# Gate projection over two tiles at a time, a respaced attention schedule, and Ln/Exp in place of the reciprocal, in a hybrid decoder layer on eight cores

## The diff under test

- z of main tiles is projected for two tiles at once: 256 columns to a matmul, half as many matmuls. The two z buffers become one buffer with a pair index; the sample tile keeps the old form.
- The schedule in B0 and A: transposes stand two pieces apart (in A and for the first tile of a B0 pair), those of the second tile of a pair begin later, and the values follow the scores by three pieces instead of two where a tile has a z.
- The reciprocal of the denominators moves from VectorE to ScalarE as Ln, then Exp with scale -1. FIN is split in three: FIN (sums, VectorE), FINL (Ln and Exp, ScalarE), FINY (product and gate, VectorE), with FINY one piece behind.
- The two row buffers of q, k and v together become one q buffer and three k/v buffers. The rotary of k and of q are separate instructions; the sample rows are stored by one DMA instead of 16.

```diff
+    def z_pair(ta, tb):
+        g = tb["g"]
+        ta["zi"], tb["zi"] = 0, 1
+        for c2 in range(0, g["nqc"], 2):
+            b, u = take_acc()
+            for j in range(2):
+                st = dict(op="Z2", t=tb, ta=ta, c2=c2, h=j, slot=g["z_slot"] + c2 // 4, bank=b, use=u, i=len(pieces))
...
+                if ti >= 3 and len(late) == 2:
+                    z_pair(*late)
...
-        i = t["p"][-1]["i"] + 3
+        second = t["z"] and t["kind"] == "main" and t["zi"]
+        gap = 2 if g["isA"] or t["z"] and not second else 1
+        i = t["p"][-1]["i"] + ((6 if g["isA"] else 5) if second else 3)
...
-            i += 1
+            i += gap
...
-                put(i + b + 2, 0, op="PV", **st)
+                put(i + b + lag, 0, op="PV", **st)
...
+                put(i + len(blocks) + lag - 1, 2.5, op="FINL", t=t, un=un)
+                put(i + len(blocks) + lag, 0.7, op="FINY", t=t, un=un)
...
+                elif op == "Z2":
...
+                    for k in range(16):
+                        mm = e.matmul(p_acc[st["bank"]][:, j * 256:(j + 1) * 256], lhsT=wslot[st["slot"]][:, k, cw * 128:(cw + 1) * 128],
+                                      rhs=xall[:, s0:s0 + 2, k, :], start=(k == 0), stop=(k == 15))
...
+                        op_ = e.activation(out=(zTA if g["isA"] else zTB)[:, :, c2 + j, :],
+                                           in_=p_acc[st["bank"]][:, j * 256:(j + 1) * 256].rearrange("p (a b) -> p a b", a=2),
+                                           func=AF.Silu, bias=bfm[:, b:b + 1])
...
+                elif op == "FINL":
+                    un = st["un"]
+                    e.wait_ge(r_den, un["fs"])
+                    e.activation(out=dsum[:], in_=dsum[:], func=AF.Ln).then_inc(r_ln, 1)
+                    e.wait_ge(r_ln, un["fs"])
+                    e.activation(out=dsum[:], in_=dsum[:], func=AF.Exp, scale=-1.0).then_inc(r_rec, 1)
...
-                e.reciprocal(out=dsum[:], in_=dsum[:]).then_inc(r_rec, 1)
-                e.wait_ge(r_rec, un["fs"])
...
-                        if n >= 2:
-                            e.wait_ge(packed, n - 1)
+                        if n >= 3:
+                            e.wait_ge(packed, n - 2)
...
+                        if st["c0"] == 0 and n:
+                            e.wait_ge(packed, n)
+                    dst = kvf[n % 3][:, 0:st["w"]] if st["what"] == "kv" else qf[:, st["c0"]:st["c0"] + st["w"]]
...
+                    rope(e, t, kv[:, 0:nk], 0, nhk)
+                    if t["full"]:
...
+                        rope(e, t, qf[:, 0:nq], nhk, nh)
...
-                        for s in range(NSAMP):
-                            e.dma_start(out=sst[g["name"]][s, g["C"] - 8:g["C"], :], in_=kv[s * 8:(s + 1) * 8, :]).then_inc(stored[n % 2], 16)
+                        e.dma_start(out=sst[g["name"]][:, g["C"] - 8:g["C"], :], in_=kv).then_inc(stored[n % 3], 16)
```

More of the change, by code:

```diff
@@ L104, in z_pieces @@
             t["z"].append(st)
+    def z_pair(ta, tb):
[5 more added lines that the diff above has]
+                st = dict(op="Z2", t=tb, ta=ta, c2=c2, h=j, slot=g["z_slot"] + c2 // 4, bank=b, use=u, i=len(pieces))
+                pieces.append(st)
+            ta["z"].append(st)
+            tb["z"].append(st)
     for g, kv, q, z in zip(GROUPS, (0, 2, 0, 4), (1, 3, 1, 2), (None, None, 5, 0)):
@@ L116, in make_plan @@
                 late.append(t)
-                if g["name"] == "B0":
+                if g["name"] == "B0" and ti == 1 or g["isA"] and ti == 3:
                     z_pieces(late.pop(0))
[L119 to L125, removed]
+                if ti >= 3 and len(late) == 2:
+                    z_pair(*late)
+                    late = []
+        assert not late
         g["end_piece"] = len(pieces)
@@ L167, in make_plan @@
             un = dict(no=count["unit"], t=t, hf=hf, first_u=count["u"])
+            un["z"] = t["z"] if not g["isA"] else (t["z"][hf:hf + 1] if t["kind"] == "samp" else t["z"][2 * hf:2 * hf + 2])
+            lag = 3 if t["z"] else 2
+            if un["z"]:
+                i = max(i, un["z"][-1]["i"] - 3)
             count["unit"] += 1
@@ L173, in make_plan @@
                 put(i + b, 2, op="QK", **st)
-                put(i + b + 2, 0, op="PV", **st)
+                put(i + b + lag, 0, op="PV", **st)
                 kv_user[kt["kv"]] = st["u"]
             un["last_u"] = st["u"]
-            put(i + len(blocks) + 1, 0.5, op="FIN", t=t, un=un)
+            put(i + len(blocks) + lag - 1, 0.5, op="FIN", t=t, un=un)
+            if t["kind"] == "main" and g["name"] in ("B0", "A"):
+                put(i + len(blocks) + lag - 1, 2.5, op="FINL", t=t, un=un)
+                put(i + len(blocks) + lag, 0.7, op="FINY", t=t, un=un)
             t["qk_end"] = i + len(blocks) - 1
@@ L335, in build_program @@
         sampNA, sampDA = sb("sampNA", [128, 8, 128], F32, R5), sb("sampDA", [128, 8, 128], F32, R5 + 4096)
-        zTA = [sb(f"zTA{i}", [128, 8, 128], BF16, R5 + 8192 + 2048 * i) for i in range(2)]
+        zTA = sb("zTA", [128, 2, 8, 128], BF16, R5 + 8192)
         ytile = [sb(f"ytile{i}", [128, 4, 128], BF16, R5 + 12288 + 1024 * i) for i in range(2)]
@@ L344, in build_program @@
         R6 = nxt()
-        xT = [sb(f"xT{i}", [128, 16, 128], BF16, R6 + 4096 * i) for i in range(4)]
-        qkv = [sb(f"qkv{i}", [128, 1280], F32, nxt()) for i in range(2)]
+        xall = sb("xT", [128, 4, 16, 128], BF16, R6)
+        xT = [xall[:, i] for i in range(4)]
+        qf = sb("qf", [128, 1024], F32, nxt())
+        kvf = [sb(f"kvf{i}", [128, 512], F32, nxt()) for i in range(3)]
         rt = [sb(f"rt{i}", [128, 18, 2, 8], F32, nxt()) for i in range(2)]
@@ L360, in build_program @@
         dsum = sb("dsum", [128, 512], F32, nxt())
-        zTB = [sb(f"zTB{i}", [128, 4, 128], BF16, nxt()) for i in range(2)]
+        zTB = sb("zTB", [128, 2, 4, 128], BF16, nxt())
         zTsB = sb("zTsB", [128, 4, 128], BF16, nxt())
@@ L416, in build_program @@
         y_out = sems("y_out", 8)
-        n_st, n_cb, n_w, n_ys, n_fa, n_fd, n_fs, n_y, n_c = [0, 0], [0] * 4, [0] * 6, [0, 0], 0, 0, 0, 0, 0
-        w_use = {"b2kv": 1, "b2q": 1}
+        n_st, n_cb, n_w, n_ys, n_fa, n_fd, n_fs, n_y, n_c = [0, 0, 0], [0] * 4, [0] * 6, [0, 0], 0, 0, 0, 0, 0
+        w_use, y_last = {"b2kv": 1, "b2q": 1}, 0
         n_w[0] = n_w[1] = 1
@@ L426, in build_program @@
                 st["store"] = NSAMP if t["kind"] == "samp" else int(t["kind"] == "main" and t["col0"] >= CH - g["pst_rows"])
-                n_st[t["n"] % 2] += st["store"]
-                t["stored"] = n_st[t["n"] % 2]
+                n_st[t["n"] % 3] += st["store"] > 0
+                t["stored"] = n_st[t["n"] % 3]
             elif st["op"] == "CL":
@@ L442, in build_program @@
                     n_fs += 1
-                    n_y += 1
                     un["fs"] = n_fs
[L445 to L448, removed]
+                    un["y_before"] = y_last
+            elif st["op"] == "FINY":
+                un = st["un"]
+                n_y += 1
+                un["y"] = t["y_last"] = y_last = n_y
+                if g["isA"] and un["hf"] == 1:
+                    n_ys[t["fi"] % 2] += 1
+                    un["ys"] = n_ys[t["fi"] % 2]
             elif st["op"] == "SFIN":
@@ L521, in pe_attention @@
                                           rhs=xT[n % 4][:, k, :], start=(k == 0), stop=(k == 15))
+                    if st["h"] == 1:
+                        mm.then_inc(acc_full[st["bank"]], 1)
+                elif op == "Z2":
+                    if st["h"] == 0 and st["use"]:
+                        e.wait_ge(acc_free[st["bank"]], st["use"])
+                    j, cw, s0 = st["h"], (st["c2"] + st["h"]) % 4, st["ta"]["n"] % 4
+                    for k in range(16):
+                        mm = e.matmul(p_acc[st["bank"]][:, j * 256:(j + 1) * 256], lhsT=wslot[st["slot"]][:, k, cw * 128:(cw + 1) * 128],
+                                      rhs=xall[:, s0:s0 + 2, k, :], start=(k == 0), stop=(k == 15))
                     if st["h"] == 1:
@@ L690, in act_attention @@
                 g, n = t["g"], t["n"]
-                if op in ("P", "Z"):
+                if op in ("P", "Z", "Z2"):
                     piece = st["i"]
@@ L702, in act_attention @@
                     c4 = st["c4"]
[L703 to L709, removed]
+                    dst = zTsA if g["isA"] else zTsB
                     for j in range(4):
@@ L713, in act_attention @@
                                            bias=bfm[:, b:b + 1])
+                    op_.then_inc(acc_free[st["bank"]], 1)
+                elif op == "Z2" and st["h"] == 1:
+                    e.wait_ge(acc_full[st["bank"]], st["use"] + 1)
+                    c2 = st["c2"]
+                    old = tiles[n - 2]
+                    if old["kind"] == "main" and old["g"] is g:
+                        e.wait_ge(y_done, old["units"][c2 // 4]["y"])
+                    for j in range(2):
```

(75 more changed lines are left out.)

30 lines of the change are left out of this document (10 added, 20 removed).

## What the kernel has to compute

```python
h = x @ w_in + b_in       # split: qa,ka,va,za | (q,k,v) x 3 groups | zb, ga, gb
q, k = rope(q), rope(k)   # the first 16 of each head's 64 dims
oa = banded_attention(qa, ka, va, window 128, sink in the denominator)   # 16 q heads, 2 kv heads
ob = combine over (window, dilation) (128,1) = B0, (512,4) = B1, (2048,16) = B2   # 8 q, 4 kv heads
ya, yb = oa * silu(za), ob * silu(zb)
m = sigmoid(ga) * (ya @ w_br_a) + sigmoid(gb) * (yb @ w_br_b)
y = layernorm(alpha * x + m @ w_out) * ln_g + ln_b
```

## The kernel as it stood

| | before |
|---|---|
| median of 3 runs | 2245.11 us |
| profiled execution, its own time | 2247.43 us |
| its span | 2245.6 us |
| TensorE busy | 1961.1 us (87%) |
| VectorE busy | 898.7 us (40%) |
| ScalarE busy | 599.3 us (27%) |
| GpSimd busy | 563.1 us (25%) |
| spans of the eight cores | 2210.6 to 2245.6 us |
| mean granted clock of TensorE | 0.944 to 0.955 |

### One profiled run, no edit

One profiled execution on the slowest core, in us unless ns is written; L12 is line 12 of the kernel. 1 busy time (PEld: TensorE's weight loads), 2 busy tenths in 40 slices (PEclk: granted clock), 3 DMA queues, 4 the chain that ended last, 5 costly groups with the idle time before them and its releaser, 6 DMA issues.

```text
span 2245.6 us, 37016 instructions; the slowest of 8 cores (2210.6 to 2245.6 us)
## 1 busy us (share of the span) xinstructions
PE 1961.1 (87%) x13702; PEld 1011.6 (45%) x13702; DVE 898.7 (40%) x1372; ACT 599.3 (27%) x840; POOL 563.1 (25%) x848
## 2 busy tenths in 40 slices
PE   4899979986778776888888769999999999989996
PEld 1344434444444343555555434544445445444442
DVE  0344535552545553566566641111111111106654
ACT  0233322222323331454444331111111111101211
POOL 3444434441223223121111101111111111103433
PEclk9999989997989888999999989999999999999998
DMA  9888799789785469555454396444544423395731
GB/s 162 152 152 155 144 154 153 144 131 190 164 173 134 97 124 184 154 139 138 112 138 118 92 248 169 96 97 92 118 92 88 103 57 63 53 231 183 279 104 75
DMA packets 73470, 306.09 MB, mean 136 GB/s; under 512 B 21968, under 2 KB 33104, under 8 KB 62160
## 3 DMA queue, kind: packets, MB, share of 16 engines
q0 software_dynamic: 29664, 122.48, 33.6%
q10 hardware_dynamic: 3584, 89.27, 14.7%
q1 hardware_dynamic: 40048, 91.99, 12.8%
HBM read 383.82 MB, written 131.60 MB: 230 GB/s over the span
## 4 chain that ended last, share of the span: by engine, by line
PE 65%; DMA 13%; DVE 9%; issue 5%; ACT 3%; POOL 3%; SPq 1%; DVEq 0%; POOLq 0%; ACTq 0%
PE p_acc L507 17%; PE p_ga L624 10%; PE p_gb L629 10%; PE p_o L664 7%; PE p_ma L640 5%; PE p_acc L520 5%; DMA cbk<-ck_b 4%; PE p_mb L645 3%; DVE dsum L911 2%; PE p_ot L565 2%; DVE dsum L921 2%; DMA w<-w_b2q 2%; DMA pst_b<-qkv 1%; PE p_tr L535 1%; DMA xg<-xs 1%
## 5 line engine op out<-in xcount | busy, mean ns | idle before, releaser
L507 PE MATMUL p_acc<-w,xT 128*128 128x512 bf16 (+1 forms) x2800 | 669.5, 387 | 45.2 <-DMA w<-w_b2kv 21.2
L507 PEld LDWEIGHTS p_acc<-w,xT 128*128 128x128 bf16 x2800 | 265.0, 102 | 335.8 <-issue 125.1
L957 DVE TENSOR_TENSOR tA<-p_ma,sa 128x512 f32<-128x512 f32 (+1 forms) x80 | 48.9, 612 | 548.0 <-PE p_ma L640 522.2
L624 PE MATMUL p_ga<-xg,wch 128*128 128x512 bf16 (+1 forms) x1280 | 252.0, 350 | 5.6 <-DMA xg<-xs 5.6
L629 PE MATMUL p_gb<-xg,wch 128*128 128x512 bf16 (+1 forms) x1280 | 248.4, 347 | 0.0
L664 PE MATMUL p_o<-wo,mT 128*128 128x512 bf16 x1088 | 238.7, 383 | 7.7 <-DVE hs L969 6.7
L740 ACT ACTIVATE PT<-p_st 128x1024 bf16<-128x1024 f32 x165 | 168.8, 1023 | 255.9 <-PE p_st L549 147.0
L520 PE MATMUL p_acc<-xT,w 128*128 128x128 bf16 x3264 | 214.7, 228 | 13.5 <-DVE qkv L811 13.5
L520 PEld LDWEIGHTS p_acc<-xT,w 128*128 128x128 bf16 x3264 | 199.4, 103 | 28.4 <-issue 26.6
L1035 POOL TENSOR_TENSOR rt<-qkv,cs_sb 128x192 f32<-128x192 f32 (+3 forms) x90 | 53.3, 592 | 587.5 <-DVE qkv L811 586.9
L825 DVE TENSOR_TENSOR PT<-PT,maskt 128x1024 bf16<-128x1024 bf16 x165 | 121.9, 744 | 180.9 <-ACT PT L740 180.7
(11 more groups left out here) (106 smaller groups left out, 2023.9 us busy)
## 6 DMA issues: line engine op xcount, KB each, us to landing
sst_b<-cache_b ACTq DMA_DIRECT2D x64, 1020.0 KB, 7.5
xT<-xt POOLq DMA_DIRECT2D x73, 512.0 KB, 7.8
wch<-wch POOLq DMA_DIRECT2D x16, 1408.0 KB, 12.4
hs<-xo SPq DMA_DIRECT2D x17, 1024.0 KB, 7.9
y<-hs SPq DMA_DIRECT2D x17, 1024.0 KB, 4.3
cbk<-ck_b POOLq DMA_DIRECT2D x16, 1024.0 KB, 12.9
sst_b<-cache_b ACTq DMA_DIRECT2D x16, 1008.0 KB, 8.3
xs<-xT SPq DMA_DIRECT2D x17, 512.0 KB, 9.0
```

The lines of the kernel that those rows point to most:

```text
L507: mm = e.matmul(p_acc[st["bank"]][:, 0:st["w"]], lhsT=xT[n % 4][:, k, :], rhs=wslot[st["slot"]][:, k, 0:st["w"]], start=(k == 0), stop=(k ...
L624: mm = e.matmul(pg[s][0][:, 0:nn], lhsT=w[:, k, :], rhs=x[:, :, k, :], start=(k == 0), stop=(k == 15))
```

## On the chip

The kernel now needs 3.0% less time.

| | before | after |
|---|---|---|
| median | 2244.72 us | 2178.27 us |
| ratio, with its 95% interval | | 0.9704 [0.9685, 0.9723] |
| profiled execution, its own time | 2247.43 us | 2179.12 us |
| its span | 2245.6 us (core 6) | 2177.3 us (core 2) |
| TensorE / VectorE busy | 1961.1 / 898.7 us | 1932.5 / 745.7 us |

The account below looks back on a forecast made before the run. TensorE's column stream was the floor in B0 and A, but handovers between projection and attention filled the rest. Gains of 30, 10 and 10 us, less 5 for DMA, took 2245 to 2200 us, range 2160 to 2240.

Parts of the forecast that it names:

- its terms beside the reciprocals: In B0 and A: 10 us from wider z matmuls, 10 us from wider spacing, less 5 us for DMA.
- The reciprocals: Projection and attention of B0 and A: 48 VectorE reciprocals, 90 us on the chain of waits, a third (30 us) gained.
- The price on ScalarE: In B0 and A: Ln and Exp cost about 0.60 us each, like an eviction of the same size, 58 us in all.
- The two tables: ScalarE, B0 and A: if Ln and Exp lie apart, 48 units add two 1.28 us loads each, 123 us.
- the strongest way to the other side: B0 and A: added ScalarE table loads delay exponentials and values while the q buffer holds projection banks; about 2260 us.
- The width of z: z projection in B0 and A: 3072 matmuls become 1536 of twice the columns; only weight-load extra goes, about 10 us.
- The spacing: Attention in B0 and A: wider spacing takes 15 us of TensorE's 47.6 us transpose waits, 10 after overlap.
- Row buffers and stores: B1 and B2: only the row ring changes there, so nothing was taken off.
- Time that meets the DMA again: B0 and A: time won meets the remaining cache loads (70 us of chain) and B0's DMA share again; 5 us off.

## Review

### Why the prediction was right, and where its sum was wrong

**The outcome.** Forecast were 2200 us, 2160 to 2240, a gain of 45 us, with 0.50 on faster by over 2%; measured are 2178.27 us and a ratio of 0.9704 [0.9685, 0.9723], 66 us. The time fell for two main reasons, worth about the same. Moving the reciprocal of the denominators from VectorE to ScalarE as Ln and Exp is worth 33 us: the old kernel with this (and the gate one piece later) took 0.9853 of its time, and the changed kernel with the reciprocal put back on VectorE 0.9853 as well. The other half, 33 us, came with the pairing of tiles, and of that 29 us by the order of the pieces alone, z for two tiles in a run behind both projections (0.9863 to 0.9734, with matmuls and Silu as narrow as before; 20 to 38 us by the intervals). The forecast was right in its class and range, and in part by luck: its terms beside the reciprocals came to 15 us, of which the runs show none where it put them, and the order of the pieces, worth about twice that, stood in no term.

**The reciprocals: right in size, and in the main in mechanism.** The prediction took 90 us of reciprocals from the chain of waits and a third of that, 30 us, as the gain, since other releasers end close behind. Measured are 33 us; the third itself was a guess without a working. It said that while a reciprocal runs VectorE masks no scores, frees no projection bank and copies no keys. The price on ScalarE was foreseen at 0.60 us an instruction and is 0.62 and 0.63 us. With the reciprocal put back in the changed kernel, TensorE waits 23.8 and 10.9 us for sums and masks of the sample attention held up on VectorE; in the changed kernel 6.6 and 0.5 us. With Ln and Exp put in the old kernel, the waits for projection banks fell from 31 to 20 us (mean over the cores, 490 to 1320 us). Two of the named ways brought nothing there: the waits for masked scores stayed at 16 us, and those for the copy of the keys rose from 15 to 30 us, as the gate, one piece later, stands right ahead of it. And not all of the 33 us are waits: these fell by 20 us in all, and TensorE's busy time in A fell by 12 us, at a granted clock of 0.96 in place of 0.93. No run separates the clock's share, and the prediction had no term for it.

**The two tables: the strongest way to the other side didn't come.** It needed Ln and Exp in different tables, and two loads more to each of 48 units. Ln had a load ahead of it 6 times in the changed kernel, and Exp behind Ln none. The Trainium skill, page "ScalarE: Activation LUTs", section "Table sets: the hidden batching unit", names a set that has both exp and ln; the trace agrees. In the old kernel with Ln/Exp alone Ln was preceded by 30 loads in 48 units, yet the loads on ScalarE between 490 and 1320 us (one core) were 99, and 98 before: a Silu in between asks for a load anyway, and it only falls to Ln rather than to the next exponential.

**The width of z: the step that failed.** The prediction divided busy time by matmuls, 66 ns for 128 columns, took the stream for unchanged and only what the weight loads add for what can go, and expected 10 us. With every wide matmul split in two narrow ones that load the same weights twice, the changed kernel takes 0.9710 [0.9695, 0.9724] in place of 0.9704: nothing. A piece of 32 narrow matmuls lasts 1.95 us and one of 16 wide ones 1.91 us, and there are 96 of them, so 4 us could be had at most. The 66 ns also counted matmuls at the lower clock: in the old kernel's B0 some of these pieces last 3.57 us and most 1.95 us. A single piece at full clock shows the price. The Trainium skill, page "TensorE: Matmul & The Clock Gate", part "What happens when you issue a matmul", puts the fixed share of a matmul behind another at about 2.5 ns. The trace agrees: 1.95 us less one matmul's 0.22 us over the 31 others is 56 ns, 2.5 ns over the 53.3 ns that 128 columns take at 2.4 GHz.

**The spacing: also failed.** Transposes two pieces apart and values three pieces behind the scores were given 10 us, out of 47.6 us of waits ahead of transposes. With the old spacing put back the changed kernel took 0.9691 [0.9674, 0.9707] of the old time, no more than with the new. The waits ahead of transposes were not even fewer with the new spacing: 29.5 us as the mean over the cores, against 23.5 with the old. The waits only move. With the new spacing the values wait less for masked scores (3.0 against 21.6 us), transposes and scores less for the queries' copy (1.5 against 27.5) and projections less for k and v to leave their bank (0 against 10.2); but the scores wait longer for the exponentials ahead of them (38.0 against 13.0), and the waits for keys (22.6 against 10.6) and cache loads (51 against 42) are longer. In all they are 146 us against 145.

**What was left out: the order of the pieces.** The prediction treated the pairing as a matter of matmul width and said nothing of when z comes. That order, put alone into the kernel with Ln/Exp and the new row buffers, took the mean wait of TensorE for the copy of the keys, over eight cores from 490 to 1320 us, from 29.6 to 10.2 us, and all its waits there from 173 to 153 us, while the first gate matmul came 26 us earlier. TensorE's own busy time up to the gates fell as well, from 618 to 608 us for the same work, with the granted clock in B0 at 0.90 in place of 0.88 (means over the cores). The waits for keys come from the order of the lists, as the kernels and a timeline show: with one tile at a time VectorE has the key copy of the next B0 tile in the same piece as the gate, behind it, and the gate waits for Ln and Exp, which ScalarE has behind four Silu and two table loads. With z in a run the copy stands two pieces ahead of the gate or two behind it. The first half of the change had itself made these waits longer, from 15 to 30 us. That the order of the pieces gave the time is shown by the run; that it did so mainly by way of the key copy is read from waits and lists, and no run moved the copy alone. Wide Silu, two of 471 ns in place of four of 368 ns to a bank, may add 7 us (0.9691 against 0.9724 with the old spacing); the two intervals just touch.

**Row buffers and stores: nothing to be measured, and no term in the sum.** One q buffer, three k/v buffers and one store in place of 16 gave no time on top of Ln and Exp (0.9863 [0.9827, 0.9898] against 0.9853 [0.9836, 0.9871]). A stop of 18.4 us at the start of A looked like a gain to be had. It went, and three waits for the gate's weights, 24.6 us together and 16.8 us the longest, stood in its place. Whether they help once the tiles are paired wasn't tried. The prediction gave them nothing in B1 and B2 and no term in B0 and A.

**Time that meets the DMA again.** Taken off were 5 us. The waits for the loads of sample caches rose from 33 to 51 us as the mean over the cores. If all 18 us count as given back, this term was too small by more than a factor of three.

So the first half of the gain was forecast in size and in the main in mechanism. In the second half two terms of 10 us turned out nil, and one of about 29 us was missing from the sum.

### What to carry to other kernels

Where every engine walks one list in order, ask of each long or waiting instruction what stands behind it on its own engine; here 48 reciprocals of 3.35 us on VectorE cost the kernel 33 us, and two instructions of 0.6 us on ScalarE did the same work without that. Look at pairs that stand in the same piece: a gate that waits for another engine, had the key copy right behind it, for which TensorE waited 26.0 us in B0, and 0.5 us once the copy stood two pieces away. When a change has a new shape and a new order together, price the order by itself: here the wide matmul was worth nothing and the place of the pieces 1.3%. A wait on a store or a buffer in the profile is time to be won only if nothing else ends at the same moment; here the next DMA did.

### What the runs showed of the hardware

A run of 16 accumulating matmuls of 256 columns, each with its own weights, took 1.91 us, and 32 of 128 columns with twice the weight loads 1.95 us: at full clock halving the weight loads saved only 0.04 us of 1.95 us. A table load on ScalarE took 1.283 us and the next activation began within 0.02 us of its end (706.00 plus 1.28, then 707.29). VectorE's reciprocal of 512 columns took 3.35 us, and Ln and Exp of a tile of the same size 0.62 and 0.63 us on ScalarE (1.35 us from the start of one to the end of the other, 707.29 to 708.64).
